# Two gate chunks of a latent attention's input projection: another number format and another place in the order

### What is the reference?

```python
def _even_mixer(x, pos, w_in, ...):
    p = x @ w_in                                   # x: 528 tokens x 1024
    p_gate, p_rec, p_q, p_kv, p_kpe = jnp.split(p, cuts, axis=-1)   # widths 512, 512, 256, 128, 32
    y_rec = _rglru_group(p_gate, p_rec, ...)       # conv, two sigmoid gates from w_rg, scan, times gelu(p_gate)
    y_att = _mla_group(p_q, p_kv, p_kpe, ...)      # norms, then q = . @ w_uq, kv = . @ w_ukv, rope, attention
    return jnp.concatenate([y_rec, y_att], axis=-1) @ w_out
```

### What was edited?

The last two gate chunks are moved in the weight stream, right behind the other eleven, and computed like them as three rounded products. ScalarE makes two more rounded copies and GpSimd two more subtractions, DVE scales all four gate tiles by the norm (before: two, the others took the normed X), and GpSimd makes the four GELU inputs in one go before it sets a row of the key tile to one. The semaphore for the normed X falls away.

```diff
 CHUNKS = [...
-          ("evin", 11), ("uq", 2), ("uk", 1), ("evgate", 2), ("rg", 1), ("uv", 1), ...
+          ("evin", 13), ("uq", 2), ("uk", 1), ("rg", 1), ("uv", 1), ...
...
 # TensorE
                 norm_sum(1, T2, 6, lambda t: QT2[:, 2 + t])
-                for n in range(2):
+                for n in range(4):
                     linear2_parts(1, tiles(XHE), tiles(XLE), IN_EVEN)
...
-                pe.wait_ge(S["x_fin"], 1)
-                for n in range(2):
-                    linear2([take()], lambda k: X[:, k], DT)
                 wt = take()
                 for n in range(8):
...
 # ScalarE
                 for j in (2, 3):
                     evac2([(ALL, PREC[:, j, 3:])])
+                    high(first + 9 + j, place=IN_EVEN)
                 inverse_deviation(T2, 128, "eps2")
-                for j in range(2):
+                for j in range(4):
                     evac2([(ALL, PG[:, j])])
...
                 fn(KT2[HD:96], KPE[HD:96]..., ACT.Copy).then_inc(S["k_ready"], 1)
-                for j in (2, 3):
-                    evac2([(ALL, PG[:, j])])
-                act.wait_ge(S["ev_scaled"], 4)
+                act.wait_ge(S["ev_scaled"], 6)
                 for n in range(8):
...
 # VectorE
-                ins.then_inc(S["x_fin"], 1)
...
-                for j in range(2):
+                for j in range(4):
                     dve.wait_ge(S["act_evac"], w.next("act_evac"))
                     scaled(PG[:, j], 1).then_inc(S["ev_scaled"], 1)
...
-                dve.wait_ge(S["act_evac"], w.next("act_evac", 8 + 2))
+                dve.wait_ge(S["act_evac"], w.next("act_evac", 8))
...
 # GpSimd
-                for n in range(use_of("evin") + 6, use_of("evin") + 11):
+                for n in range(use_of("evin") + 6, use_of("evin") + 13):
                     low(n, IN_EVEN)
...
-                pool.wait_ge(S["ev_scaled"], 3)
-                gelu(0, 10)
-                pool.wait_ge(S["ev_scaled"], 4)
-                gelu(1, 1)
+                for j in range(4):
+                    pool.wait_ge(S["ev_scaled"], 3 + j)
+                    gelu(j, 1 if j else 10)
                 pool.wait_ge(S["mla_ones"], 1)
-                pool.wait_ge(S["gelu_in"], w.next("gelu_in", 2))
+                pool.wait_ge(S["gelu_in"], w.next("gelu_in", 4))
                 g.memset(KT2[96:97], 1.0).then_inc(S["mla_ones"], 1)
                 pool.wait_ge(S["mla_ones"], 2)
-                gelu(2, 13)
-                gelu(3, 1)
```

More of the change, by code:

```diff
@@ L45 @@
           ("merge", 8), ("wout", 8), ("ple", 10),
-          ("evin", 11), ("uq", 2), ("uk", 1), ("evgate", 2), ("rg", 1), ("uv", 1), ("evout", 8), ("up0", 32), ("down0", 32),
+          ("evin", 13), ("uq", 2), ("uk", 1), ("rg", 1), ("uv", 1), ("evout", 8), ("up0", 32), ("down0", 32),
           ("odqk", 16), ("odg", 16), ("odv", 16), ("odout", 16), ("up1", 32), ("down1", 32)]
@@ L358, in build @@
             p_in meta_in out_done ln_cent ln_out c2_in c3_in hot_in bvec_out wr_in route_x lam_exp gelu_in gelu_th
-            gelu_done w_hi w_lo x_hi x_lo lru_t pad_zero lru_x lru_r lru_done mla_ones q_ready k_rope k_ready m_rows m_in mla_s mla_p mla_o mla_om mla_d mla_dm mla_y mla_ym ret_s ret_used ret_o ret_y decay_in sum_part sq_pair hl_kept g_lo roped y_hi y_lo route_t route_c sq_added route_z gate_scaled ev_scaled x_fin r_meta widx_ready widx_c""".split()
+            gelu_done w_hi w_lo x_hi x_lo lru_t pad_zero lru_x lru_r lru_done mla_ones q_ready k_rope k_ready m_rows m_in mla_s mla_p mla_o mla_om mla_d mla_dm mla_y mla_ym ret_s ret_used ret_o ret_y decay_in sum_part sq_pair hl_kept g_lo roped y_hi y_lo route_t route_c sq_added route_z gate_scaled ev_scaled r_meta widx_ready widx_c""".split()
         S = {n: ctx.enter_context(nc.semaphore(n)) for n in names}
@@ L2696, in dve_even @@
                 for t in range(DT):
-                    ins = v.scalar_tensor_tensor(out=XA[:, t], in0=XA[:, t], scalar=vec("final_norm", t), in1=RN[:, META:],
+                    v.scalar_tensor_tensor(out=XA[:, t], in0=XA[:, t], scalar=vec("final_norm", t), in1=RN[:, META:],
                                                  op0=ALU.mult, op1=ALU.mult)
-                ins.then_inc(S["x_fin"], 1)
                 dve.wait_ge(S["act_evac"], w.next("act_evac", 1))
@@ L3082, in layout @@
     uk, uv = ukv[:, :, 0].reshape(P, 512), ukv[:, :, 1].reshape(P, 512)
-    chunks += [ev[:11], blocks(uq).reshape(2, 4, P, 2, P).transpose(0, 2, 1, 3, 4).reshape(2, P, 8, P),
-               np.concatenate([uk, uv], 1).reshape(1, P, 8, P), ev[11:], rg.transpose(1, 0, 2)[None],
+    chunks += [ev, blocks(uq).reshape(2, 4, P, 2, P).transpose(0, 2, 1, 3, 4).reshape(2, P, 8, P),
+               np.concatenate([uk, uv], 1).reshape(1, P, 8, P), rg.transpose(1, 0, 2)[None],
                np.concatenate([uv, uk], 1).reshape(1, P, 8, P)]
```

### What does the profiler show before the change?

How to read it: one execution, slowest core, us unless ns; L and a number is a source line. 1 busy time by engine, 2 the same in 40 slices (tenths; PEclk the granted TensorE clock), 3 DMA queues, 4 the chain that set the end, 5 groups by cost and what they waited for, 6 DMA issues and landing times.

```text
span 2289.8 us, 30604 instructions
## 1 busy us (share of the span) xinstructions
PE 2231.5 (97%) x12082; PEld 1713.7 (75%) x12082; DVE 973.7 (43%) x1440; ACT 784.4 (34%) x1173; POOL 780.3 (34%) x422
## 2 busy tenths in 40 slices
PE   8999999999999999999999999999999999999997
PEld 5777667743333599679999999898776687888885
DVE  3776553321111485626740551751001617812724
ACT  4345554311111554653321222323222425222223
POOL 3422226211111342213444443344432053544441
PEclk9999999999999999999999999999999999999999
DMA  4421114579899332002222222322221032333330
GB/s 166 165 83 56 47 37 138 217 297 353 352 373 372 143 101 83 28 10 75 93 92 92 93 92 85 101 92 92 89 77 56 19 92 76 99 95 98 97 96 37
DMA packets 69365, 278.12 MB, mean 121 GB/s; under 512 B 13016, under 2 KB 13144, under 8 KB 56960
## 3 DMA queue, kind: packets, MB, share of 16 engines
q1 hardware_dynamic: 59408, 259.61, 32.8%
q0 software_dynamic: 9552, 16.51, 2.1%
q10 hardware_dynamic: 288, 0.34, 0.1%
HBM read 323.58 MB, written 19.42 MB: 150 GB/s over the span
## 4 chain that ended last, share of the span: by engine, by line
PE 51%; issue 3%; POOL 2%; DVE 1%; ACT 1%; POOLq 0%; DVEq 0%; ACTq 0%
PE ps L928 17%; PE ps L947 17%; PE ps L1174 5%; PE ps L1217 3%; PE ps L1201 2%; POOL weights_low L2998 2%; PE ps L962 2%; PE ps L1120 1%; PE ps L1137 1%; PE ps L1190 1%; PE ps L971 1%; PE ps L1070 1%; PE ps L1123 0%; PE ps L1003 0%; DVE normed L2119 0%
## 5 line engine op out<-in xcount | busy, mean ns | idle before, releaser
L2998 POOL TENSOR_TENSOR weights_low<-weights,parts 128x1024 fp32r<-128x1024 f32 x254 | 639.5, 2524 | 983.8 <-ACT parts L2027 983.7
L928 PE MATMUL ps<-parts 128*128 128x264 f32 x2352 | 441.8, 284 | 0.0
L947 PE MATMUL ps<-parts 128*128 128x512 f32 x1312 | 406.9, 391 | 1.1 <-ACT area L1489 1.0
L2027 ACT ACTIVATE parts<-weights 128x1024 fp32r<-128x1024 f32 x261 | 273.0, 1054 | 381.7 <-PE ps L928 128.3
L928 PEld LDWEIGHTS ps<-parts 128*128 128x128 f32 x2352 | 368.1, 188 | 0.1
L928 PE MATMUL ps<-parts,weights_low 128*128 128x264 f32 x1104 | 312.8, 283 | 0.0
L947 PEld LDWEIGHTS ps<-parts 128*128 128x128 f32 x1312 | 246.5, 188 | 54.7 <-issue 1.4
L947 PE MATMUL ps<-parts,weights_low 128*128 128x512 f32 x656 | 256.4, 391 | 0.0
L928 PEld LDWEIGHTS ps<-parts,weights_low 128*128 128x128 f32 x1104 | 208.1, 188 | 0.1
L1417 PE MATMUL ps<-area,normed 128*64 128x512 f32 x752 | 169.8, 593 | 1.6 <-DVE normed L2645 1.6
L2425 DVE TENSOR_TENSOR parts<-normed,parts 128x528 f32 (+1 forms) x64 | 152.9, 2389 | 9.6 <-DVE normed L2424 2.7
(11 more groups left out here) (517 smaller groups left out, 3785.6 us busy)
## 6 DMA issues: line engine op xcount, KB each, us to landing
weights<-in_weights SPq DMA_DIRECT2D x283, 512.0 KB, 3.6
area<-in_experts SPq DMA_DIRECT2D x141, 1024.0 KB
area<-pair_rows SPq DMA_DIRECT2D x4, 1024.0 KB, 8.1
bias_scratch<-bias_vector POOLq DMA_DIRECT2D x1, 2560.0 KB, 18.8
residual<-in_x SPq DMA_DIRECT2D x4, 512.0 KB, 8.8
area<-bias_scratch POOLq DMA_DIRECT2D x1, 2048.0 KB, 10.1
token_rows<-area SPq DMA_DIRECT2D x1, 2048.0 KB, 6.6
out_tiles<-residual SPq DMA_DIRECT2D x4, 512.0 KB, 2.8
```

The lines of the kernel that those rows point to most:

```text
L928: ins = mm(ps[:, b + h, 0:HALF], wt[:, k], x[m * DT + k][:, HALF * h:HALF * h + HALF], start=m == k == j == 0, stop=m == chunks - 1 and k ...
L947: ins = mm(ps[:, b], wt[:, k], x[:, m * DT + k, first:first + SEQ], start=m == k == j == 0, stop=m == chunks - 1 and k == DT - 1 and j == 2)
L2027: fn(high_slot(n, place), RING[:, n % SLOTS], ACT.Copy).then_inc(S["w_hi"], 1)
L2998: g.tensor_tensor(RING_LOW[:, n % SLOTS], RING[:, n % SLOTS], high_slot(n, place), ALU.subtract).then_inc(S["w_lo"], 1)
```

### How long did it take before?

| what | value |
|---|---|
| median of three runs | 2292.89 us |
| profiled execution, its own time | 2291.51 us |
| its span | 2289.8 us |
| TensorE matmul busy | 2231.5 us (97%) |
| VectorE busy | 973.7 us (43%) |
| ScalarE busy | 784.4 us (34%) |
| GpSimd busy | 780.3 us (34%) |
| mean granted TensorE clock | 0.992 |
| chain that ended last, on TensorE | 51% of the span |

### What was predicted before the run?

The prediction took TensorE to bound the kernel where the change acts. With 2.6 us gained and 4.7 us lost, the attention starts 2.1 us later: 2292.9 + 2.1 = 2295.0 us, range 2291.5 to 2298.5 us.

### Did it help?

New time over old: 1.0021, so close to no change.

| what | before | after |
|---|---|---|
| median, 20 runs each | 2292.28 us | 2297.23 us |
| profiled execution, its own time | 2291.51 us | 2296.28 us |
| its span | 2289.8 us | 2294.4 us |
| TensorE matmul busy | 2231.5 us | 2233.9 us |
| mean granted TensorE clock | 0.992 | 0.990 |

The ratio is 1.0021, 95% interval 1.0015 to 1.0028: slower by about 4.8 us. TensorE was to do 2.6 us less work and shows 2.4 us more; 2.3 us of that stand ahead of 835 us (803.6 against 801.3 us busy), where the two kernels are the same, so whole busy time does not measure this change.

A forecast was written before the change was run, and what follows sets the result against it.

The forecast's parts named there:

- The rounded products give 2.6 us back: Two plain gate chunks on TensorE: 14.3 us as they were, 11.7 us as three rounded products, 2.6 us gained.
- The extra copies and subtractions do not make TensorE wait: Extra rounded copies and subtractions fall where ScalarE and GpSimd idle, several chunks ahead, so TensorE should not wait.
- ScalarE is 6.1 us behind, TensorE fills three pairs and stops for about 5 us: Behind the narrow blocks: ScalarE finishes drain and key copy 6.1 us later; TensorE fills three bank pairs, stops about 5 us.
- The last block follows at 0.89 us a block, so the attention starts 2.1 us later: Recurrence's gate blocks: after four sigmoid blocks in 2.71 us, the rest take 0.89 us each; attention starts 2.1 us later.
- A pause lowers the clock, about 2299 us: At the attention: the 5 us pause brings 6 us at half clock, costing 3 us more; slower overall had chance 0.12.
- Nothing behind takes up the difference: From the attention on: the chain to the end runs from there, so the 2.1 us delay stays in the total.
- No change within 0.2%: Whole kernel: forecast +0.09%, counted as no change; chance 0.83 of a time within 0.2%.

### Why was the prediction right about the pause and short by the clock behind it?

**The main cause.** The change took away the two gate chunks under which ScalarE had drained the narrow blocks and copied the rotated key. The copy (3.72 us) then kept three full bank pairs waiting, TensorE stood still for 4.63 us, and its granted clock fell to half for most of the five blocks of the recurrence's gates behind it, which took 7.17 us instead of 4.69. From the end of the eleventh chunk to the attention's start (the stage, below) it was 41.4 us before and 46.2 us after: the pause and what follows it cost 4.9 us by the queue and 2.5 us by the clock, and the rounded products gave 2.6 us back. The kernel went from 2292.28 to 2297.23 us, ratio 1.0021. With the copy alone moved ahead of the narrow blocks, where ScalarE has time, the kernel took 2292.51 us; the pause shrank to 0.88 us and the clock stayed at 1.00.

**"The rounded products give 2.6 us back": held.** The two chunks took 14.24 us as plain products in the new place and take 11.68 us rounded. The move with plain products took 2299.08 us, 1.8 us above the full change, and the missing 0.8 us is there in the trace: its five blocks spent less time at half clock and took 6.36 us against 7.17.

**"The extra copies and subtractions do not make TensorE wait": held.** In the kernel after, the twelfth and thirteenth chunk follow the eleventh without a gap; the last subtraction ended at 881.9 us, and the chunk it serves starts at about 895.0 (900.84 - 5.84).

**"ScalarE is 6.1 us behind, TensorE fills three pairs and stops for about 5 us": held.** Forecast 6.1 us from the end of the narrow blocks to the end of the copy; measured 925.24 - 919.14 = 6.1. Forecast pause about 5 us; measured 4.63.

**"The last block follows at 0.89 us a block, so the attention starts 2.1 us later": this is the step that failed.** It priced the blocks behind the pause at full clock. They took 7.17 us instead of 4.69, so 2.5 us were missing from the sum: forecast +2.1, the trace has +4.8 for the stage, and the ratio gives 4.8 for the whole. With ten otherwise useless products in the pause the clock stayed at 1.00, the stage came out at +2.3 us, and the kernel at 2295.71 us, ratio 1.0011 (about 2.5 us, interval 0.5 to 4.6): that is the forecast's sum, with its clock. The other 0.2 us is in the sum itself. Before, the last sigmoid block ended 6.29 us after the table load (924.83 to 931.12 us), so a load that ends at 927.2 us puts that block's end at 933.5 and not at 933.2.

**"A pause lowers the clock, about 2299 us" was named, but as the unlikely side, and in the wrong place.** It was looked for in the attention, which had 0.95 over 957 to 1024 us before and has 0.95 after. It struck the five blocks right behind the pause. Its size was near: forecast 6 us at half clock for 3 us, measured 6.8 us at half clock for 2.5 us, as 1.8 us of it fell in the pause itself. The Trainium skill, TensorE: Matmul & The Clock Gate, section "Part 1: The HAM clock gate", says that the clock has two levels, half and full, and that idleness brings the half one. By that rule the pause forecast above would have been followed by blocks at half clock; the trace agrees, with 1.00 until 925.5 us and 0.50 from 926 to 932 us. A pause of 0.88 us, with the copy moved ahead, left the clock at 1.00. The price was in reach as a bound: five blocks are 4.7 us of matmuls, and at half their clock they can take at most 4.7 us more (an estimate from that row). The measured 2.5 us are a bit over half of it, since the clock came back at 932.4 us: 5.0 us of the blocks' time was at half clock, and half of that was lost.

**"Nothing behind takes up the difference": held.** From the attention's start to the end it is 1358.6 us before and 1359.1 after.

The range of 2291.5 to 2298.5 us holds the median by its width: the sum lacked more than half of the slowdown. "No change within 0.2%" was forecast at 0.83, and the ratio is 1.0021, just outside, with the lower end of the interval at 1.0015.

### What carries over to other kernels?

Work that looks merely slow may be a cover: before moving it, list what the other engines do under it, and where that time goes when the cover is gone. When a forecast contains a pause of TensorE, price the matmuls behind it at the lower clock too; here that was 2.5 us beside 4.9 us for the queueing itself. What brought the time back to the kernel before's (2292.51 us) was not in the moved work but in the other engine's order: a copy without urgency belongs in the time in which its engine waits anyway.

### What did the runs show of the hardware?

In one profiled execution each, the same pause of 4.63 us drew the clock down at different points: 2.8 us after TensorE went idle in the kernel after (922.8 to 925.6), 4.6 us in the move alone (925.84 to about 930.4), and the half clock lasted 6.8 us in the one and 3.4 us in the other. The blocks behind the pause ran at half clock for 5.0 us (927.4 to 932.4) and 3.4 us (930.5 to 933.9), and half of that is what they lost: 2.5 us and 1.7 us (6.36 - 4.69). The cost of a pause is thus a range. A pause of 0.88 us drew nothing.

A pause is not the only thing ahead of a fall. In the attention of the kernel before, the clock was at 0.50 from 968.2 to 975.0 us, while TensorE's matmuls filled every window of 1 us; just ahead of that it had been idle for 0.68 us and then, from 966.1 us on, had run small matmuls of 16 columns. What drew the clock down there stays open.

The extra subtractions on GpSimd met DVE's convolution. Timeline of the kernel after, DVE and GpSimd. The first two DVE rows ran beside a subtraction, the third is the same instruction with none beside it:

```profile
874.08 2.51 DVE L2724 TENSOR_SCALAR area<-area,vectors 128x528 f32<-128x528 f32 x1
879.66 2.51 DVE L2724 TENSOR_SCALAR area<-area,vectors 128x528 f32<-128x528 f32 x1
885.24 0.56 DVE L2724 TENSOR_SCALAR area<-area,vectors 128x528 f32<-128x528 f32 x1
...
873.57 2.72 POOL L2990 TENSOR_TENSOR weights_low<-weights,parts 128x1024 fp32r<-128x1024 f32 x1 [4.74 <-ACT parts L2023]
879.00 2.88 POOL L2990 TENSOR_TENSOR weights_low<-weights,parts 128x1024 fp32r<-128x1024 f32 x1 [2.70 <-ACT parts L2023]
```

With the move alone, which has no extra subtractions, all four took 0.55 to 0.56 us. The Trainium skill, SBUF — State Buffer, section "Who interferes with whom", has tensor_scalar among the DVE operations that can take the port pair it shares with GpSimd; the trace agrees that one waits for the other, 2.51 us against 0.56, the long ones ending 0.3 us after the subtraction beside them. It cost nothing here: the last convolution ended at 891.8 us, and its result was wanted at 919 us.
